# Eight-core diffusion trunk: rope tables computed on VectorE and the first loads put in another order

## What was changed

- The rope tables are no longer loaded. 160 small columns (16 row values and 64 column values each for cosine and sine) come with the small constants, and VectorE makes both tables from them with two broadcast products of 128x1024, once for each layer (`dve_tables`).
- The large constants (`sp` from `small_cols` on, 640 KB: decay differences, triangles, ramps and others) are asked for behind x's second half and not behind its first.
- SyncE asks for x's second half when the keys' weights `rk` have landed, and not when the fourth modulation chunk has.
- The squares of the second half and their sums by pairs are computed at unit 1 and not at unit 3. The statistics and the rest stay at `H1_AT`.
- The decay tables of layer 0 move: on ScalarE into three parts behind units 9, 11 and 13, on VectorE behind the keys and queries.
- `mod_t` has one buffer and not two.

```diff
-        mod_t = T("mod_t", [128, 2, 128], F32)
+        mod_t = T("mod_t", [128, 128], F32)
...
         def act_heads(e, l):
             for u, (s, h, half) in enumerate(UNITS):
+                if l == 0 and u == 1:
+                    for kt in range(8):
+                        act_sq(e, 0, 0, 1, kt)
                 if u == H1_AT[l]:
-                    if l == 0:
-                        for kt in range(8):
-                            act_sq(e, 0, 0, 1, kt)
                     act_rs(e, l, 0, 1)
...
+                if l == 0 and u in (9, 11, 13):
+                    act_decay(e, 0, u // 2 - 4)
...
             act_rs(e, 0, 0, 0)
-            act_decay(e, 0)
...
+        def dve_tables(e, l):
+
+            rc = SP('rope_rc').rearrange("p (a b) -> p a b", a=2)
+            if l:
+                e.wait_ge(hs_done.sem, hs_done.at(l - 1, 1, 1))
+            for a in range(2):
+                ins = e.tensor_tensor(out=cs_t[:, a, :].rearrange("p (r c) -> p r c", r=16),
+                                      in0=rc[:, a, 0:16].unsqueeze(2).to_broadcast([128, 16, 64]),
+                                      in1=rc[:, a, 16:80].unsqueeze(1).to_broadcast([128, 16, 64]), op=ALU.mult)
+            ins.then_inc(cs_done.mark(l), 1)
...
-            e.wait_ge(cs_in.sem, cs_in.at(l))
+            e.wait_ge(cs_done.sem, cs_done.at(l))
...
-                if u == H1_AT[l] and l == 0:
+                if l == 0 and u == 1:
                     dve_pairs(e, 0, 0, 1, 0, 2, 4, 6)
...
             if l == 0:
+                dve_tables(e, 1)
                 dve_decay(e, 1)
...
             dve_pairs(e, 0, 0, 0, 0, 2, 4, 6)
-            dve_decay(e, 0)
+            dve_tables(e, 0)
...
                 dve_keys_queries(e, l)
+                if l == 0:
+                    dve_decay(e, 0)
                 dve_conv_gate(e, l)
...
-            e.dma_start(out=sp[:, small_cols:NS], in_=d_sp[:, small_cols:NS]).then_inc(tab_in.mark(), 16)
-            e.wait_ge(*w_here(('ada', 0, FIRST_MODS[3])))
+            e.wait_ge(*w_here(('rk', 0)))
             for l in range(DEPTH):
-                if l:
-                    e.wait_ge(hs_done.sem, hs_done.at(l - 1, 1, 1))
-                e.dma_start(out=cs_t, in_=d_tabs.rearrange("p (a b) -> p a b", a=2)).then_inc(cs_in.mark(l), 16)
                 if l == 0:
                     for kt in range(8):
                         e.dma_start(out=xT[:, kt, HS[1]], in_=xTd[:, kt, HS[1]]).then_inc(x_in[1][kt].mark(), 16)
+                if l == 0:
+                    e.dma_start(out=sp[:, small_cols:NS], in_=d_sp[:, small_cols:NS]).then_inc(tab_in.mark(), 16)
```

More of the change, by code:

```diff
@@ L116, in _sp32_layout @@
     add('inv_w', 2)
+    add('rope_rc', 160)
     add('gb_tab', 512)
@@ L236, in _emit @@
     d_bf = dram_in("spbf", [128, NB])
-    d_tabs = dram_in("tabs", [128, 2048])
     d_s0 = dram_in("s0", [128, 2, 256])
@@ L355, in _emit @@
         x_in = [[Sig(prog, "x_in%d_%d" % (half, kt), 16) for kt in range(8)] for half in range(2)]
-        cs_in = Sig(prog, "cs_in", 16)
         s0_in = Sig(prog, "s0_in", 16)
@@ L383, in _emit @@
         sq_pair = Sig(prog, "sq_pair")
+        cs_done = Sig(prog, "cs_done")
         n_done = Sig(prog, "n_done")
@@ L814, in act_shift, with act_decay @@
                          bias=mod_l[l][:, 24 * w + kt:24 * w + kt + 1], scale=1.0).then_inc(h_done.mark(l, w, half, kt), 1)
-        def act_decay(e, l):
-            if l == 0:
+        def act_decay(e, l, part):
+            if l == 0 and part == 0:
                 e.wait_ge(tab_in.sem, tab_in.at())
             e.wait_ge(lg128_done.sem, lg128_done.at())
-            for d in range(2):
+            if part < 2:
+                d = part
                 for h in range(4):
@@ L826, in act_decay @@
                              bias=LN_KS, scale=spc('rampcol_k', d))
-            for h in range(4):
-                e.activation(out=qdec[:, h, :], in_=SP('ramp_q'), func=AF.Exp, scale=lgcol[:, l * 4 + h:l * 4 + h + 1])
-            e.activation(out=sdec[:], in_=lg128[:, l * 4:(l + 1) * 4], func=AF.Exp).then_inc(dec_act.mark(l, 'all'), 1)
+            else:
+                for h in range(4):
+                    e.activation(out=qdec[:, h, :], in_=SP('ramp_q'), func=AF.Exp, scale=lgcol[:, l * 4 + h:l * 4 + h + 1])
+                e.activation(out=sdec[:], in_=lg128[:, l * 4:(l + 1) * 4], func=AF.Exp).then_inc(dec_act.mark(l, 'all'), 1)
         def act_heads(e, l):
             for u, (s, h, half) in enumerate(UNITS):
+                if l == 0 and u == 1:
+                    for kt in range(8):
+                        act_sq(e, 0, 0, 1, kt)
                 if u == H1_AT[l]:
-                    if l == 0:
-                        for kt in range(8):
-                            act_sq(e, 0, 0, 1, kt)
                     act_rs(e, l, 0, 1)
@@ L1012, in act_ffn @@
             if l == 0:
-                act_decay(e, 1)
+                for part in range(3):
+                    act_decay(e, 1, part)
             for kt in range(8):
@@ L1051, in dve_mod_fin @@
             i = MODS.index((l, cc))
-            if i >= 2:
-                e.wait_ge(mod_done.sem, mod_done.at(*MODS[i - 2]))
-            e.transpose(out=mod_t[:, i % 2, :], in_=duo.of('mod', l, cc)[:, 0:128]).then_inc(duo.by_dve.mark('mod', l, cc), 1)
+            if i >= 1:
+                e.wait_ge(mod_done.sem, mod_done.at(*MODS[i - 1]))
+            e.transpose(out=mod_t[:], in_=duo.of('mod', l, cc)[:, 0:128]).then_inc(duo.by_dve.mark('mod', l, cc), 1)
             e.wait_ge(duo.by_dve.sem, duo.by_dve.at('mod', l, cc))
-            e.tensor_tensor(out=mod_l[l][:, cc * 4:cc * 4 + 4], in0=mod_t[:, i % 2, :].rearrange("p (q j) -> p q j", q=4)[:, :, 0],
+            e.tensor_tensor(out=mod_l[l][:, cc * 4:cc * 4 + 4], in0=mod_t[:].rearrange("p (q j) -> p q j", q=4)[:, :, 0],
                             in1=spc('b_fm', 48 * l + cc * 4, 4), op=ALU.add).then_inc(mod_done.mark(l, cc), 1)
@@ L1586, in edges, with row_col @@
         return out.reshape(128, 2, 4, 32, 8)[:, :, :, (0, 31)].reshape(128, 128)
-    tabs_sample = np.concatenate([cos_s, sinP_s], 1).astype(f32)
-    tabs_prompt = np.concatenate([np.ones((128, 1024), f32), np.zeros((128, 1024), f32)], 1).astype(f32)
+    by_row = (dd64 < 32)[:, None]
+    def row_col(tab):
+        return np.concatenate([np.where(by_row, tab[:, ::64], f32(1)), np.where(by_row, f32(1), tab[:, 0:64])], 1)
+    rc_sample = np.stack([row_col(cos_s), row_col(sinP_s)], 1)
+    rc_prompt = np.stack([np.ones((128, 80), f32), np.zeros((128, 80), f32)], 1)
     in_maps = []
@@ L1597, in _host_prepare @@
             flagv = 0.0
-            tabs = tabs_prompt
+            rc = rc_prompt
             s0 = np.zeros((128, 2, 256), f32)
@@ L1605, in _host_prepare @@
             flagv = 1.0
-            tabs = tabs_sample
+            rc = rc_sample
             s0 = state_ret[b].transpose(1, 3, 0, 2, 4).reshape(128, 2, 256)
@@ L1612, in _host_prepare @@
         spc[:, o] = flagv
+        o, n = SP32_OFF['rope_rc']
+        spc[:, o:o + n] = rc.reshape(128, n)
         o, n = SP32_OFF['pool_edge']
         spc[:, o:o + n] = edge
-        m = dict(xT=np.ascontiguousarray(xs.T), sp32=spc, spbf=bfp, tabs=tabs, s0=np.ascontiguousarray(s0))
+        m = dict(xT=np.ascontiguousarray(xs.T), sp32=spc, spbf=bfp, s0=np.ascontiguousarray(s0))
         m.update(wts)
```

## The program it belongs to

```python
def _layer(x, mod, s0, rotate, ...):          # twice (DEPTH = 2)
    sh1, sc1, ga1, sh2, sc2, ga2 = jnp.split(mod, 6, axis=-1)
    h = _rms_norm(x, g_norm1) * (1.0 + sc1) + sh1
    proj = h @ w_in                            # conv, gating, pooling, retention
    ...
    yd, s_new = _retention(r, log_sigmoid(ret_decay), s0, rotate)
    x = x + ga1 * (concatenate([ya, yb, yc, yd]) @ w_out)
    h = _rms_norm(x, g_norm2) * (1.0 + sc2) + sh2
    x = x + ga2 * ((silu(gt) * up) @ w_ffn_out)

def _axial_rope(x):                            # on queries and keys, sample cores only
    r = jnp.repeat(jnp.arange(rows), 64)       # dims 0..31 turn by the row of the token
    c = jnp.arange(rows * 64) % 64             # dims 32..63 by its column
    ...                                        # cos and sin of pos * inv, [1024 tokens, 64]
```

## Baseline

| | |
|---|---|
| time, median of 3 (range) | 877.45 us (877.27 to 878.44) |
| the profiled execution | 877.69 us |
| its span, slowest core (all cores) | 876.1 us (868.8 to 876.1) |
| TensorE busy | 778.5 us, 89% |
| VectorE, ScalarE, GpSimd busy | 351.7, 303.6, 109.0 us |
| chain that ended last, by engine | PE 78%, DMA 7%, ACT 6%, issue 4%, DVE 3% |
| of it, DMA of x and of `w_ada` | 3% and 3% |
| traffic of one core, page | 105.68 MB, mean 121 GB/s |

### Profiler output for the unedited kernel

How to read it: one execution, slowest core, us unless ns; L and a number is a source line. 1 busy time by engine, 2 the same in 40 slices (tenths; PEclk the granted TensorE clock), 3 DMA queues, 4 the chain that set the end, 5 groups by cost and what they waited for, 6 DMA issues and landing times.

```text
span 876.1 us, 14172 instructions; the slowest of 8 cores (868.8 to 876.1 us)
## 1 busy us (share of the span) xinstructions
PE 778.5 (89%) x5184; PEld 358.0 (41%) x5184; DVE 351.7 (40%) x577; ACT 303.6 (35%) x507; POOL 109.0 (12%) x140
## 2 busy tenths in 40 slices
PE   1158999779999999999999989878999999999994
PEld 0023444434444444444444444533444444444441
DVE  3156375466732222222146655575742221211234
ACT  3245235466731111132134325466751111111211
POOL 1010170300000010101110052300001000001100
PEclk9998999899999999999999999999999999999998
DMA  8989685786439988568988262676258543319993
GB/s 183 152 218 146 96 140 107 111 135 145 77 71 172 163 138 151 87 110 148 151 149 156 45 106 50 123 128 114 36 110 138 104 72 73 67 34 142 155 198 127
DMA packets 33538, 105.68 MB, mean 121 GB/s; under 512 B 2240, under 2 KB 2752, under 8 KB 33216
## 3 DMA queue, kind: packets, MB, share of 16 engines
q0 software_dynamic: 27712, 92.22, 63.2%
q1 hardware_dynamic: 5760, 12.55, 4.2%
HBM read 191.72 MB, written 5.24 MB: 225 GB/s over the span
## 4 chain that ended last, share of the span: by engine, by line
PE 78%; DMA 7%; ACT 6%; issue 4%; DVE 3%; SPq 1%; DVEq 0%; POOL 0%; ACTq 0%; POOLq 0%
PE ps L452 46%; PE ps L760 17%; PE ps L725 4%; PE ps L504 3%; DMA xT_sb<-xT 3%; DMA wring<-w_ada 3%; PE ps L575 2%; DMA wring<-w_rq 1%; ACT hT L813 1%; PE ps L433 1%; PE ps L441 1%; PE ps L459 1%; ACT sqb L800 1%; ACT L925 1%; PE ps L460 1%
## 5 line engine op out<-in xcount | busy, mean ns | idle before, releaser
L452 PE MATMUL ps<-hT,wring 128*128 128x512 bf16 x1984 | 448.2, 383 | 15.9 <-DMA wring<-w_rk 7.9
L452 PEld LDWEIGHTS ps<-hT,wring 128*128 128x128 bf16 x1984 | 192.3, 98 | 252.4 <-issue 30.6
L1299 DVE TENSOR_TENSOR arena<-ps,arena 128x512 bf16<-128x512 f32 x88 | 60.8, 691 | 229.3 <-PE ps L452 228.4
L760 PE MATMUL ps<-arena,wring 128*128 128x512 bf16 x704 | 152.6, 379 | 0.0
L1007 ACT ACTIVATE arena<-ps 128x512 f32<-128x512 f32 x88 | 52.6, 597 | 237.5 <-PE ps L452 237.5
L760 PEld LDWEIGHTS ps<-arena,wring 128*128 128x128 bf16 x704 | 68.9, 98 | 83.1
L1289 DVE SCALAR_TENSOR_TENSOR xT_sb<-ps,mod,xT_sb 128x512 f32<-128x512 f32 x64 | 48.0, 749 | 130.1 <-PE ps L760 109.9
L800 ACT ACTIVATE sqb<-xT_sb 128x512 bf16<-128x512 f32 x80 | 47.7, 622 | 117.8 <-DVE xT_sb L1289 109.1
L725 PE MATMUL ps<-yTm,wring 128*128 128x512 bf16 x256 | 57.9, 379 | 0.7 <-issue 0.7
L813 ACT ACTIVATE hT<-ntmp,mod 128x512 bf16<-128x512 f32 x64 | 43.6, 713 | 28.5 <-DVE ntmp L1079 28.5
L433 PE MATMUL ps<-wring,silu_c 128*32 128x128 bf16 x768 | 17.3, 237 | 40.6 <-DMA wring<-w_ada 37.2
(11 more groups left out here) (137 smaller groups left out, 536.4 us busy)
## 6 DMA issues: line engine op xcount, KB each, us to landing
wring<-w_ada POOLq DMA_DIRECT2D x24, 1024.0 KB, 14.6
wring<-w_ffi POOLq DMA_DIRECT2D x22, 1024.0 KB, 9.6
wring<-w_ffo POOLq DMA_DIRECT2D x32, 704.0 KB, 7.8
wring<-w_dg POOLq DMA_DIRECT2D x4, 1088.0 KB, 13.4
xT_sb<-xT SPq DMA_DIRECT2D x16, 256.0 KB, 11.3
wring<-w_wo POOLq DMA_DIRECT2D x4, 1024.0 KB, 10.1
yT<-xT_sb SPq DMA_DIRECT2D x16, 256.0 KB, 3.7
wring<-w_rk POOLq DMA_DIRECT2D x2, 1024.0 KB, 21.2
```

Of the source, the lines that this page charges most:

```text
L452: ins = e.matmul(pst[:], lhsT=wv_kt(kt), rhs=hT[:, kt, HS[half]], start=(kt == 0), stop=(kt == 7))
L760: ins = e.matmul(pst[:], lhsT=wv[:, j, :], rhs=act[:, j, HS[half]], start=(j == 0), stop=(j == 21))
L1299: e.tensor_tensor(out=act[:, j, HS[half]], in0=big.of('Up', l, j, half)[:], in1=sgt[:, n % 2, :], op=ALU.mult).then_inc(big.by_dve.mark('U ...
```

## A guess before measuring

Transfers were taken to set the pace in the first 70 us, with the queries' weights deciding. An earlier request, unchanged landing time and free moved work summed to 1 to 3 us gained, likeliest 1.8: 875.6 us, range 872.8 to 878.0.

## Timing with the edit

The kernel now needs 0.57% more time.

| | before | after |
|---|---|---|
| time, median (range) of 4 runs | 877.36 us (877.13 to 878.44) | 882.69 us (881.26 to 883.56) |
| ratio, 95% interval | 1 | 1.0057 (1.0042 to 1.0072) |
| the profiled execution, its slowest span | 877.69, 876.1 us | 883.56, 881.9 us |
| mean span of the eight cores | 872.6 us | 876.5 us |

The change made the kernel slower by 5.3 us. Every kernel here has some executions in which the cores of one die run slower as a whole; ratios, and means over several executions, leave these out. Less is moved now: the page of after, here its span, its busy times and its queues, has 2 MB less on SyncE's queue (`q1`; 12.55 MB before), and TensorE is as busy as before (778.5 us).

The account below looks back on a forecast made before the run.

Parts of the forecast that it names:

- Which wait counts: First 70 us: TensorE waits for keys' weights until 53.00 us, queries' weights until 70.04 us; only the second wait counts.
- The keys' weights 3.5 us earlier, near 49.5 us: Start: without the rope tables and the early 640 KB of constants, the keys' weights land about 3.5 us earlier.
- The fifth tile of x at 56 to 57 us: x's second half, 2 MB at 351 GB/s, takes about 6 us plus start; queries' weights requested about 2 us earlier.
- The constants in the idle stretch: The 640 KB of constants fall largely into the stretch where the DMA engines are only 0.40 busy.
- the landing of the queries' weights: Ahead of unit 4: from request to use, the queries' weights keep their 11.5 us.
- Work moved on VectorE and ScalarE: Costs nothing: about 2.4 us of VectorE masks behind the queries fit its 3.91 us wait; layer 1 tables fall under feed-forward matmuls.
- The restart at a lower clock: At the start, on the slower outcome: TensorE, idle longer, restarts at a lower clock; part of about 879.5 us.
- The other side: x's second half lands no earlier, constants contend with queries' weights 2 us, TensorE restarts slower: about 879.5 us; slower chance 0.13.

## Afterwards

### Why the prediction was wrong

**The main cause.** The kernel became slower (882.69 us against 877.36) because SyncE asks for x's second half only when the keys' weights have landed. GpSimd asks for the queries' weights only when the fifth tile of that half is there, and TensorE needs them at unit 4, the first of the queries. With SyncE's one wait put back and all else kept, the kernel took 0.9963 of the time before (0.9945 to 0.9982), against 1.0057 for the whole change. The late request does two things: the DMA engines run dry for about 2 us on every core (6 GB/s between 50 and 52 us on the slowest), and the 640 KB of constants queued behind x fall into the transfer of the queries' weights, for which TensorE waits. Put alone into the kernel before, the late request made 1.0025 of its time (1.0008 to 1.0043); with it kept and the constants alone put back, the changed kernel took 1.0018 (1.0001 to 1.0036). So about half of what the late request costs the changed kernel (0.9963 to 1.0057) comes only together with the late constants (0.9974 to 1.0018 without them). Below, before and after name the two kernels. The rest of the change, taken as a whole, is a gain: with x and the constants at their old places, so with the tables made by VectorE, the earlier squares and the moved decay work, the kernel took 0.9974 of the time before (0.9961 to 0.9987). How this gain is shared between them was not tried.

**Which wait counts: right for after, half right for before.** The prediction said that of the waits for weights only that for the queries' weights counts. After the change it sets unit 4 on all eight cores (4.0 to 6.4 us), with the norm's statistics of the second half long done. Before, it came last on three cores only, by 1.0 us at most; on the other five the statistics did. The core that the prediction read was one of the three, and a mean over the cores would have said that there is little to gain from the weights alone.

**The keys' weights 3.5 us earlier, near 49.5 us: the point in time was right, the gain too large.** They are used at 49.6 us on the mean of the cores. But before that mean was 51.3 us, and the 53.0 us from which the prediction counted were those of one late core, so the gain is 1.7 us. With nothing but that wait of SyncE put back they are used at 50.7 us.

**The fifth tile of x at 56 to 57 us: this is the step that failed.** The prediction took x's second half at the 351 GB/s that the row of 53 to 58 us showed before, plus a start, and came to about 7 us from the request to the fifth tile, so that the queries' weights would be asked for 2 us earlier. Measured were 9.2 us (49.4 to 58.6 us, means), so they were asked for 1.8 us later (58.6 against 56.8 us), though the keys' weights were early. Of the 3.8 us between the forecast and this, about 2.1 are the longer transfer, and about 1.7 come from counting from one core's 58.56 us, where the mean before was 56.8. The rate of 351 GB/s was that of a full pipe in the middle of a transfer. After a dry stretch the slowest core moved 6 GB/s for 2 us and then 247 GB/s, and then:

```profile
53.00:55.00 2.00, 2.00 (x6) 0.74 (x5) 0.25 (x1) 0.00 (x0) 0.00 (x0) 1.00 0.98 264
55.00:57.00 2.00, 2.00 (x9) 0.76 (x8) 1.04 (x2) 0.00 (x0) 0.00 (x0) 1.00 0.95 165
```

In these rows of that core (DMA share and GB/s are the last columns) the engines are busy and the rate falls by a third; why was not tried. The constants are not it: with them asked for early and x late, the fifth tile took 9.1 us as well.

**The constants in the idle stretch: wrong.** The prediction put the 640 KB into the stretch with a DMA share of 0.40, from 58 to 63 us. Before, that stretch followed the end of x's transfer; from 58 to 60 and from 60 to 62 us the slowest core had DMA shares of 0.25 and 0.27. With x late there is none, and the shares are 0.91 and 1.04. So the landing of the queries' weights did not keep its time: from the request for them to unit 4 it was 11.4 us before, 12.1 after, and 10.2 with the constants asked for early and x late. The constants make 1.9 us of it, in one profiled execution of each kernel.

**Work moved on VectorE and ScalarE: right for the mean core, not shown for the slowest.** VectorE's masks, put behind the queries, eat into its wait for the outer products, which falls from 3.91 to 2.06 us and does not vanish. Timeline of after, core 1:

```profile
127.15 1.85 DVE L1109 TENSOR_TENSOR dmaskT<-dmaskT,sp_sb 128x128 f32<-128x128 f32 x8
...
131.52 0.42 DVE L1157 TENSOR_TENSOR arena<-arena,ps 128x256 f32<-128x256 f32 x1 [2.06 <-PE ps L518]
```

From the first matmul of the values to the end of the span a core took 762.0 us on the mean before, 763.1 after and 761.5 with only the two placements undone: the mean core shows no cost of the moved work. The slowest core may: over several executions it stands 4.0 to 4.2 us above the mean in the kernels that load the tables (the kernel before, and the same with the late request alone), and 5.0 to 5.4 us in all six that have the tables by VectorE and the moved work, wherever x and the constants are asked for, and also with the squares put back to unit 3 (5.4 us). Which of the other parts makes this 1 us was not tried.

**The restart at a lower clock: no difference.** TensorE runs the first eight matmuls of unit 4 in 3.42 us before and 3.57 after, on the slowest core of each, against 1.89 in later units: behind the waits ahead of it the granted clock is at its lower level (0.50, 1.2 GHz) in both. With both placements undone TensorE waits less there (for the queries' weights on two cores, 1.3 us at most), and five of the eight cores run these matmuls in 1.89 us, where no core of before is under 2.8 us and none of after under 3.2.

**The other side, named and priced too low.** The prediction gave x landing late, constants in the way and a lower clock as the way to 879.5 us. The first two came true together. By unit 4 they make 2.5 us of the mean core (70.7 against 68.2 us); the mean span grew by 3.8 us in the profiled executions, and the slowest core stood 5.4 us above the mean instead of 3.5. The 1.3 us of the mean behind unit 4 are not clear of the noise: over 22 executions of the kernel before, the mean of the cores lay between 871.7 and 874.8 us. The wider spread does not come from the late request, since it is there with x asked for early too (5.3 us) and not in the kernel before with the late request alone (4.1 us).

Of the hardware's part in the dry stretch the Trainium skill, page "DMA: Bandwidth & Descriptors", section "Anatomy of one DMA — SWDGE (gpsimd) path", says that the fixed cost of a transfer is about 2 us, most of it the time until the last write is confirmed, and only then is the semaphore raised. The trace of after fits this, without showing how much of the gap is the confirmation: on the slowest core the rate is 41 GB/s from 49.0 to 49.5 us and 8 from 50.0 to 50.5, the landing that SyncE waits for is seen at 50.90 us, and the rate is 193 GB/s again only from 52.0 us.

### What to carry to other kernels

A wait that chains one engine's request to another queue's landing leaves the DMA engines empty from the last byte to the first byte of the next transfer, on every core at once; in a start that waits for loads, let the next request overlap the transfer before it. Count what must have moved by the time of the wait that ends last, at the mean rate of that stretch with its gaps and not at the best rate that a window shows. And a gate that looks like a brake can be what keeps a small urgent transfer ahead of a deep queue: with GpSimd's wait for x's fifth tile taken out, so that the queries' weights were asked for at 30.4 us, the changed kernel took 1.0195 of the time before, and 1.0057 with it.

### What the runs showed of the hardware beyond the expected

- Two queues on the same DMA engines share them, whatever the order of need. With GpSimd's queue kept full, a tile of x of 256 KB took 24.0 us (median) from request to landing on the slowest core, against 6.4 us with that queue empty, while the total over 61.5 to 79 us, in which five of these tiles came, was 206 GB/s; 256 KB every 4.3 us are 61 GB/s, about 30% of it. The Trainium skill, page "DMA: Bandwidth & Descriptors", section "Queues, rings and completion order", says that each DMA engine takes turns between the queues that have work for it, a packet at a time; that both queues advance agrees with it.
- The rate of the start does not follow from the share of busy time: the slowest core of after had a DMA share of 0.98 at 264 GB/s and of 0.95 at 165 GB/s in windows next to each other.
